# Low parts of ten weight blocks per layer made by GpSimd instead of VectorE, under a semaphore of their own

## The diff under test

`POOL_LOWS` lists twenty loads: in each layer, the loads whose buffer is freed by the blocks 2 to 11 behind the last block of the mixer's output projection, which are ten loads of the up projection's first half (units 4 to 13). Their low parts are made by GpSimd, behind its tail copies, and counted by `s_lo_pool`. `low_of` gives for each load the semaphore and the count that its readers and the raw ring wait for.

```diff
+POOL_LOWS = sorted(n for c in (1, 5) for b in range(CHAINS[c].ended + 2, CHAINS[c].ended + 12) for n in NEXT_LOADS.get(b, ())
+                   if BLOCKS[b].phase == "up")
+LOW_COUNT = [sum((m in POOL_LOWS) == (n in POOL_LOWS) for m in range(n + 1)) for n in range(LOADS)]
...
+        s_lo_pool = sem("w_lo_made_by_pool")
...
+        def low_of(n):
+
+            return s_lo_pool if n in POOL_LOWS else s_lo, LOW_COUNT[n]
...
                 if n >= RING:
-                    sp.wait_ge(s_lo, n - RING + 1)
+                    sp.wait_ge(*low_of(n - RING))
...
             def one_half(b, ready=None, kbs=None):
...
                 if 0 in kbs:
-                    pe.wait_ge(s_lo, LOAD[b] + 1)
+                    pe.wait_ge(*low_of(LOAD[b]))
...
             def split_ahead(b):
 
                 for n in NEXT_LOADS.get(b, ()):
-                    if n not in (KEY_SLOT_LOAD, LATE_LOAD):
+                    if n not in (KEY_SLOT_LOAD, LATE_LOAD) and n not in POOL_LOWS:
                         split(n)
...
+            def split_low(b):
+
+                for n in NEXT_LOADS.get(b, ()):
+                    if n in POOL_LOWS:
+                        s, cols = SLOT[n], BLOCKS[LOAD_FIRST[n]].k * P
+                        pool.wait_ge(s_hi, n + 1)
+                        pool.tensor_tensor(w_lo[s][:, 0:cols], raw[n % RING][:, 0:cols], w_hi[s][:, 0:cols].bitcast(F32),
+                                           ALU.subtract).then_inc(s_lo_pool, 1)
...
             def first_half(layer):
...
                 for i in range(FC):
                     b = FIRST["up", layer, 0] + 2 * i
                     wait_drained(pool, b)
                     pool.tensor_copy(tails[:, i, 0:2], g_pad[(g0 + i) % 2][:, HALF:HALF + WF - 1]).then_inc(tail_saved, 1)
+                    split_low(b)
+                    split_low(b + 1)
```

More of the change, by code:

```diff
@@ L646, in _ @@
             sp.wait_ge(s_pages, 16)
-            sp.wait_ge(s_lo, O_LOAD + 1)
+            sp.wait_ge(*low_of(O_LOAD))
             sp.wait_ge(buffers_free, 1)
@@ L2366, in _ @@
             stage_q(0)
-            pool.wait_ge(s_lo, O_LOAD + 1)
+            pool.wait_ge(*low_of(O_LOAD))
             pool.wait_ge(gemm_done, O0)
```

## The program it belongs to

```python
def conv_ffn(h, buf, w_up, w_dw, b_dw, w_down):
    g, val = jnp.split(h @ w_up, 2, axis=-1)
    g, tail = causal_depthwise_conv(g, buf, w_dw, b_dw)
    return (jax.nn.gelu(g) * val) @ w_down, tail

# trunk, per layer; y is the output of the mixer (convolution module or attention)
    x = x + gate_m[:, None, :] * rmsnorm(y, g_post_mix[l])
    h = modulated_rmsnorm(x, g_pre_ffn[l], shift_f, scale_f)
    y, tail = conv_ffn(h, ffn_buf[l], w_ffn_up[l], w_ffn_dw[l], b_ffn_dw[l], w_ffn_down[l])
```

## Where the time went without the edit

| what | value |
|---|---|
| time, median of 3 | 1517.26 us (1515.9 to 1518.6) |
| profiled execution, its span | 1516.4 us |
| TensorE matmul busy | 1470.4 us (97%) |
| TensorE weight load busy | 1352.5 us (89%) |
| VectorE busy | 979.4 us (65%) |
| ScalarE busy | 909.1 us (60%) |
| GpSimd busy | 257.3 us (17%) |
| chain that ended last | PE 82%, DVE 8%, ACT 5% |
| TensorE clock granted | 9 or more tenths in all 40 slices |

### Its profile

How to read it: one execution, slowest core, us unless ns; L and a number is a source line. 1 busy time by engine, 2 the same in 40 slices (tenths; PEclk the granted TensorE clock), 3 DMA queues, 4 the chain that set the end, 5 groups by cost and what they waited for, 6 DMA issues and landing times.

```text
span 1516.4 us, 28436 instructions
## 1 busy us (share of the span) xinstructions
PE 1470.4 (97%) x11288; PEld 1352.5 (89%) x11288; DVE 979.4 (65%) x1486; ACT 909.1 (60%) x1658; POOL 257.3 (17%) x446
## 2 busy tenths in 40 slices
PE   5999989999999999999999989999999999999998
PEld 3888659999999999999889956779999999999997
DVE  4799965897653887644537346664797654776643
ACT  4699876786643776544425546664686643666633
POOL 1489810000000232100000022210000000222200
PEclk9999999999999999999999999999999999999999
DMA  9887683255554455653337266663255554455553
GB/s 363 312 292 277 254 282 103 73 169 168 176 186 147 140 168 167 193 169 131 125 107 274 87 224 238 215 213 108 79 159 172 166 194 145 145 176 167 188 170 101
DMA packets 71765, 273.76 MB, mean 181 GB/s; under 512 B 8032, under 2 KB 10096, under 8 KB 71120
## 3 DMA queue, kind: packets, MB, share of 16 engines
q1 hardware_dynamic: 65248, 246.44, 48.1%
q0 software_dynamic: 6096, 25.15, 5.0%
q10 hardware_dynamic: 288, 0.35, 0.1%
HBM read 262.80 MB, written 8.85 MB: 179 GB/s over the span
## 4 chain that ended last, share of the span: by engine, by line
PE 82%; DVE 8%; ACT 5%; issue 2%; DMA 1%; SPq 1%; DVEq 0%; ACTq 0%
PE ps L715 60%; PE ps L692 7%; PE ps L962 4%; PE ps L771 2%; DVE w_lo L1658 2%; PE ps L1015 1%; PE ps L1021 1%; PE ps L998 1%; SPq L604 1%; PE ps L1082 1%; DMA ada_s<-w_ada_dram 1%; DVE y L1959 1%; PE ps L1049 1%; PE ps L1034 1%; DVE ps L1848 1%
## 5 line engine op out<-in xcount | busy, mean ns | idle before, releaser
L715 PE MATMUL ps<-h_hi,w_hi 128*128 128x288 f32 x1920 | 572.2, 298 | 8.2 <-DVE w_lo L1658 5.7
L715 PE MATMUL ps<-h_lo,w_hi 128*128 128x288 f32 x1920 | 566.2, 295 | 0.0
L715 PE MATMUL ps<-h_hi,w_lo 128*128 128x288 f32 x1920 | 566.1, 295 | 0.0
L1658 DVE TENSOR_TENSOR w_lo<-raw,w_hi 128x1024 fp32r<-128x1024 f32 (+1 forms) x296 | 387.2, 1309 | 230.6 <-ACT w_hi L1225 230.4
L1225 ACT ACTIVATE w_hi<-raw 128x1024 fp32r<-128x1024 f32 (+1 forms) x309 | 346.9, 1124 | 107.4 <-PE ps L715 73.1
L715 PEld LDWEIGHTS ps<-h_hi,w_hi 128*128 128x128 f32 x1920 | 360.9, 188 | 16.0 <-DVE w_lo L1658 7.8
L715 PEld LDWEIGHTS ps<-h_lo,w_hi 128*128 128x128 f32 x1920 | 360.9, 188 | 0.9
L715 PEld LDWEIGHTS ps<-h_hi,w_lo 128*128 128x128 f32 x1920 | 360.8, 188 | 0.0
L715 PE MATMUL ps<-act_hi,w_hi 128*128 128x288 f32 x704 | 208.3, 296 | 0.0
L715 PE MATMUL ps<-act_lo,w_hi 128*128 128x288 f32 x704 | 207.7, 295 | 0.0
L715 PE MATMUL ps<-act_hi,w_lo 128*128 128x288 f32 x704 | 207.0, 294 | 0.0
(11 more groups left out here) (256 smaller groups left out, 2072.8 us busy)
## 6 DMA issues: line engine op xcount, KB each, us to landing
raw<-w_k_dram SPq DMA_DIRECT2D x245, 512.0 KB, 3.5
raw<-w_down_dram SPq DMA_DIRECT2D x64, 704.0 KB, 4.1
ada_w<-w_ada_dram SPq DMA_DIRECT2D x71, 512.0 KB, 6.2
k_page<-cache_kt_dram SPq DMA_DIRECT2D x32, 512.0 KB, 5.1
v_page<-cache_v_dram POOLq DMA_DIRECT2D x32, 512.0 KB, 5.1
ada_h<-w_ada_dram SPq DMA_DIRECT2D x7, 512.0 KB, 6.3
ada_u<-w_ada_dram SPq DMA_DIRECT2D x6, 512.0 KB, 16.1
ada_g<-w_ada_dram SPq DMA_DIRECT2D x6, 512.0 KB, 5.8
```

The source lines that it names most:

```text
L715: mm = pe.matmul(ps[:, BANK[b], 0:HALF], lhsT=w[s][:, kb * P:(kb + 1) * P], rhs=v[:, at, :] if down else v[:, at, lo:hi], start=(at == 0 a ...
L1658: dve.tensor_tensor(w_lo[s][:, 0:cols], raw[n % RING][:, 0:cols], w_hi[s][:, 0:cols].bitcast(F32), ALU.subtract).then_inc(s_lo, 1)
```

## Forecast, written ahead of the run

TensorE (97% busy) was taken to bound the kernel; 1.4 us gained in each of two layers made 2.8 us, 1517.26 - 2.8 = 1514.5. The stated prediction was 1514.6 us, range 1512.8 to 1517.4.

## On the chip

Slower: a run takes 1.4% more time than it did.

The changed kernel takes 1537.79 us (median of 4 runs, 1536.94 to 1539.43) against 1516.96 us (4 runs) for the kernel before: 20.8 us more, ratio 1.0136, 95% interval 1.0123 to 1.0149. The forecast was 1514.6 us, range 1512.8 to 1517.4.

A forecast was written before the change was run, and what follows sets the result against it.

The forecast's parts named there:

- the price of GpSimd's work: Ten low parts per layer: each move takes 1.2 us off VectorE and needs 2.40 us on GpSimd.
- each high part ends early enough: After the first moved block: high parts in time, GpSimd needing 5.2 us where TensorE needs 6.3 for two blocks.
- stand still only for low parts: Where the change acts, TensorE waits only for late low parts: 0.68, 0.18, 0.21 and 1.20 us in the first layer.
- one new break: At the first moved block, about 291.8 us: GpSimd's low part ready at about 292.8, a new TensorE break of 1.0 us.
- the three later waits: TensorE's first-layer waits at 301.77, 305.40 and 310.03 us, 0.18, 0.21 and 1.20 us, go; the second layer repeats this.
- the 1.4 us that were forecast: Gain per layer: the fifth block after the first moved one starts at 308.6 instead of 310.03 us.
- The way it might have ended slower: GpSimd releases raw buffers late, 0.5 us break at each of ten blocks per layer: 5 us slower, 1522; slower: 0.06.

## Review

### Why the prediction was wrong

**What made the kernel slower.** While GpSimd's subtraction reads SBUF, a VectorE instruction with two SBUF operands does not run, and the other way round. Each of the moved low parts took 1.2 us off VectorE and held it for about 2 us: `act_lo` went from 0.45 to 2.42 us, the pair of convolution taps from 1.07 to 3.09, the gate's product from 0.45 to 2.63, each under a subtraction of GpSimd recorded with 2.4 to 2.9 us. ScalarE waited up to 3.5 us for these results and made the next high part later, and so TensorE waited for the low parts made from them, up to 2.2 us each. With the subtraction replaced by fills of the same length, which read nothing, and all waits kept, the kernel took 1514.6 us instead of 1537.8, and VectorE's instructions had their old lengths; with the subtraction added to the kernel before as work nobody needs, 1555.1 instead of 1517.9. So the exclusion is shown from both sides: without the reading the whole loss is gone, and the reading alone, with every low part still made as before, brings a greater one.

**How it adds up.** In each layer, over seven blocks at the beginning of the up projection, from TensorE's first wait there to the statistics matmul of the norm, it needed 33.1 us instead of 24.6, 8.5 us more. Then it ran at 1.2 GHz, a matmul every 0.24 us instead of 0.13 for some 16 of them, 1.7 us; the granted clock was 0.59 from 320 to 324 us, behind a stretch with 10 us of idle time in 36 and two breaks of 2 us at its end, and 1.00 there in the kernel before. A last break, 12 us behind the statistics matmul, costs 0.4 us. That is 10.6 us a layer and 21.1 in two, read from the same matmuls in both profiles, where the medians differ by 20.8.

**The step that failed** is the price of GpSimd's work. The prediction took 1.2 us off VectorE for each moved low part and put what GpSimd's subtraction does to VectorE's other instructions at nothing; the only ground that it gave was that GpSimd's 2.40 us had been measured "while VectorE was fully busy in the convolution". The runs showed about 2 us added to one VectorE instruction by each subtraction. With that fell the next step, that each high part ends early enough: counted from TensorE's first wait, the first late one began 3.2 us later than before, and where three waits should have gone, there were four of 1.15 to 2.19 us for low parts in each layer, and one of 2.00 us in front of the statistics matmul. The measurement of 2.40 us was right and did not carry over. In the convolution VectorE adds taps in PSUM, and such an instruction reads only one tensor from SBUF. Its durations in the kernel before, shortest, median and longest in ns, differ by 12 ns at most, although subtractions of GpSimd (2374 to 2417 ns) ran beside some of them:

```profile
L1848 DVE SCALAR_TENSOR_TENSOR ps<-u_p,par,ps x142: 744/748/756, 53.3 to 192.2; 128x512 f32<-128x512 f32 x142
```

Where the low parts were moved, VectorE's instructions read two: `prod` and `act_hi`, `ge` and `val`, `g_pad` and `cv`, `x` and `y`. The operands stand in the profile's rows; the prediction looked only at the engine's load.

The Trainium skill states this rule in "SBUF — State Buffer", section "SBUF: two separate sides": VectorE and GpSimd share a pair of ports that is locked, not divided, for a whole instruction, and VectorE with two SBUF inputs meets it only against a GpSimd instruction that reads SBUF. The runs agree on each point: the fills cost VectorE nothing (0.46 us for `act_lo` under a fill), the copies with one operand did (`cv` 907 ns on average instead of 518), the taps in PSUM kept their length, and a GpSimd subtraction that finds VectorE at work takes 2.91 to 3.44 us.

**What held.** At the beginning of the up projection TensorE did stand still only for low parts, and one new break did come in front of the first moved block (forecast 1.0 us, measured 0.74). The rest held once GpSimd read nothing: with the fills in place of the subtraction the three later waits were gone, the seven blocks took 23.2 us instead of 24.6 in each layer, the 1.4 us that were forecast, and the kernel took 3.3 us less than the kernel before beside it (1514.6 against 1517.9; by the interval 1.8 to 5.2), where 2.7 had been forecast. So GpSimd's 2.4 us behind the high part fits the ring.

**The way it might have ended slower** was named as GpSimd releasing raw buffers late, at 1522 us. The direction came true, the mechanism did not: the fills hold the buffers as long and cost nothing. That the direction agrees with this rival is luck.

The range, 1512.8 to 1517.4, was drawn around a sum in which the price of moving work was only the length of the moved instruction. No term stood for what the engine that receives the work does to the one that gives it up.

### What to carry to other kernels

Before work goes from VectorE to GpSimd, look at the operands of what VectorE runs at that time, not at how busy it is: instructions with two SBUF tensors and a GpSimd instruction that reads SBUF take turns, so a subtraction of 2.4 us on GpSimd relieves VectorE of 1.2 us and holds it for about 2. It did no harm where VectorE had slack (the same move 24 blocks later: ratio 0.9995) or where each VectorE instruction took one tensor from PSUM (744 to 756 ns beside GpSimd's subtractions), and it brought nothing where VectorE was not late. In a profile the sign is an instruction of one shape with two lengths, 0.45 and 2.4 us here, and a busy time that rises although work was taken away.

### What the runs showed of the hardware that was not expected

- The exclusion is counted as busy time, not as a wait: the held instruction is recorded as running, and the busy view shows VectorE at 31.5 of 36 us, of which 14 to 15 us are added length (seven instructions, about 2.1 us each). The list of waits names GpSimd's low part as the cause, which is only the last link.
- A write by GpSimd does not hold VectorE (`act_lo` 0.46 us under a fill); a read of one operand does.
- Two breaks of 2 us of TensorE at the end of a stretch with 26 of 36 us busy were followed by about 3.5 us at 1.2 GHz, in both layers at the same place.
